# Ordering GpSimd's expert gathers by twos: input rows of two slots, then output rows of the two

## Chip, cores and metric

The kernel runs on one core of one Trainium2 chip. The metric is the device time of one execution in microseconds.

## What is computed

One encoder block over 16 meta tokens and 256 tokens of width 2048, in float32: a state-space mixer and a windowed attention in parallel, merged, and then a feed-forward layer of 16,384 single-neuron experts (PEER). The change touches the last part alone. For each token, 8 heads choose 16 experts each:

```
eidx = e1 * PEER_KEYS + e2                       # 16 experts per token and head
gate = softmax(sc)
u = take(u_emb, eidx)                            # input rows, 2048 floats each
a = einsum('cd,chkd->chk', h, u)
w = gate * gelu(a)
v = take(v_emb, eidx)                            # output rows, 2048 floats each
out = einsum('chk,chkd->cd', w, v)
```

## The kernel before

Everything up to the choice of experts takes the first 700 us. From there the expert stage runs, and the engines work on it side by side.

The 256 tokens are two tiles of 128, and the 8 heads of a tile are four pairs of heads, so there are 8 pairs (PAIRS). A pair has 32 picks (PICKS). For pick i of pair p, with the running number m = 32p + i, one **input gather** (`input_rows_of`, L660) fetches for each of the 128 tokens on the partitions the row of `u_tab` that the token chose, 8 KB a row and up to 1 MB in all. VectorE then multiplies it with the tokens and sums (L1741, one dot product for each pick). When a pair's 32 dots are done, the weights are made and turned (`weights`). The **output gathers** of the pair (`output_rows_of`, L679) take rows of `v_tab` by token, 128 rows for each of 32 slots, and TensorE sums them with the weights (`picked`, L2216). A pair's output gathers run one pair behind its input gathers.

Both kinds are indirect DMAs with a bounds check: experts of the last 36 key rows (XT) are not gathered but computed densely. Those blocks of both tables come over SP's own queue, and TensorE and VectorE handle them between the picks: turning and multiplying the input blocks (L2241, L2248) during about the first 110 picks after pair 0, then one-hot chunks and gates (L1699, L1701, L1723 on VectorE, L2274 on TensorE), then the output blocks (L2292).

The buffer `uv` has UV = 4 slots, each with a half for input rows and a half for output rows. An input gather of pick m waits until the dot of pick m-4 has freed its half (`s_dot`, `freed_by`). An output gather of pick m waits until TensorE's product of pick m-4 has freed the other half (`s_ex`). In the last pair both halves serve output rows.

GpSimd issues all gathers from one queue, in program order, with its waits in line. The loop at L683 sets that order: for each pair p and pick i the input gather of (p, i), then the output gather of (p-1, i). At the start of pair 1 the first four input gathers are issued ahead of the loop's own. Pair 0 has input gathers only, and the loop's ninth round (p = 8) has output gathers only.

Of the kernel before, what the change touches and what calls it, by code (L numbers as in the profile page):

```python
# [75 lines left out]
def build(nc, W, keys, par, bw, cw, meta, x, gffn, gfin, u_tab, v_tab, out):  # L76
    top = ExitStack()
    with top:
# [38 lines left out]
        ybT = sbt(mix, "ybT", [P, HEADS, SEQ])  # L117
        yT = sbt(mix, "yT", [P, CT, SEQ])
        _, wh3 = over(("to_wh3", [P, 6 * D - (KT * L + 10 * L + KVH * HD + (HEADS + CT) * SEQ)]), ("wh3", [P, 2, D]))
        gates = sbt(mix, "gates", [P, GATES * SEQ])  # L120
        with ExitStack() as its:
# [253 lines left out]
        def chosen(T, h):  # L375

            return CHOSEN.index((T, h))
# [48 lines left out]
        def input_place(m):  # L426

            k = m - TOPK
            if 0 <= k < TOPK and k % TWICE >= UV:
                return uv[:, m % UV, 1, :], s_vv[m % UV], k // TWICE  # L430
            uses = m // UV if m < TOPK else TOPK // UV + (k // TWICE if m < PICKS else TOPK // TWICE + (m - PICKS) // UV)
            return uv[:, m % UV, 0, :], s_u[m % UV], uses

        def freed_by(m):

            k = m - TOPK
            if m < TOPK + UV:
                return m - UV
            if m < TOPK + TWICE:
                return -1  # L440
            return m - TWICE if m < PICKS + UV else m - UV
# [159 lines left out]
        def _(pool):  # L601
# [43 lines left out]
            def input_rows_of(p, i):  # L645

                T, h, j = p // 4, 2 * (p % 4) + i // TOPK, i % TOPK
                m = PICKS * p + i
                if j == 0:
                    pool.wait_ge(s_eid, chosen(T, h) + 1)  # L650
                if p == 0 and i == 1:
                    pool.wait_ge(s_rows, TT)
                if p == 0 and i == 2:
                    pool.wait_ge(s_wdone, RING + W_PQ + 2)
                if p == 0 and i == TOPK + UV:
                    pool.wait_ge(s_sq2, 1)
                rows_to, landed, _ = input_place(m)
                if freed_by(m) >= 0:
                    pool.wait_ge(s_dot, UV + freed_by(m) + 1)
                pool.indirect_dma_start(rows_to, None, u_tab,  # L660
                                        bass.IndirectOffsetOnAxis(ap=eid[:, p, i:i + 1], axis=0),
                                        bounds_check=E0 * NK - 1, oob_is_err=False).then_inc(landed, 16)

            def output_rows_of(p, r):

                m = PICKS * p + r
                if r == 0:
                    pool.wait_ge(s_eT, turned(p))
                rows_to, landed, _ = output_place(m)
                if m < UV:  # L670
                    pool.wait_ge(s_dot, PICKS + m + 1)
                elif m < LAST + UV:
                    pool.wait_ge(s_ex, m + 1)
                elif m < LAST + TWICE:
                    pool.wait_ge(s_dot, m - LAST - UV + PICKS * PAIRS + 1)
                else:
                    pool.wait_ge(s_ex, m - UV + 1)
                last = (NK if m < UV or LAST + UV <= m < LAST + TWICE else E0) * NK - 1
                pool.indirect_dma_start(rows_to, None, v_tab,  # L679
                                        bass.IndirectOffsetOnAxis(ap=eidT[:, p, tokens_of(p, r):tokens_of(p, r) + 1], axis=0),  # L680
                                        bounds_check=last, oob_is_err=False).then_inc(landed, 16)

            for p in range(PAIRS + 1):  # L683
                for i in range(PICKS):
                    if p == 1 and i == 0:
                        for r in range(UV):
                            input_rows_of(p, r)
                    if p < PAIRS and not (p == 1 and i < UV):
                        input_rows_of(p, i)
                    if p:  # L690
                        output_rows_of(p - 1, i)
                    if p == 0 and i == 8:
                        pool.wait_ge(s_wdone, RING + W_PQ + 3)
                        pool.memset(zd[:, :, :], 0.0).then_inc(s_zero, 1)
# [1721 lines left out]
```

## Time and profile before

| what | value |
|---|---|
| device time, median of 3 | 1921.96 us (1919.48 to 1923.14) |
| the profiled execution's own time | 1921.12 us |
| span of the profiled execution | 1919.2 us |
| TensorE's mean granted clock | 0.943 |
| TensorE / VectorE / GpSimd busy | 91% / 67% / 49% of the span |
| moved by the DMA engines | 608.83 MB, of it 435.04 MB in GpSimd's queue |

The span is the time from the first to the last instruction; the execution's own time holds a little around it. Busy shares are averages over stages with different limits, so the stretches have to be read one by one. The DMA row gives the mean busy share of the core's 16 DMA engines. A granted clock of 1.00 is 2.4 GHz and one of 0.50 is 1.2 GHz.

### The profile page before, as it was taken

How to read it: one execution, taken by the hardware profiler on the slowest of the kernel's cores; microseconds unless marked ns; L12 is line 12 of the kernel's file. 1: busy time of each engine (PE TensorE's matmuls, PEld its weight loads, DVE VectorE, ACT ScalarE, POOL GpSimd, SP SyncE). 2: the span in 40 equal slices, each digit the busy share in tenths (PEclk: the TensorE clock that was granted, in tenths of full speed). 3: DMA queues.
4: the chain of work that ended last, by engine and by line, in shares of the span. 5: the costliest groups of instructions: out<-in, count | busy, mean ns of one | idle time of the engine just before them, and what ended most of it. 6: DMA issues, size and time to landing. Idle time of an engine off the chain costs nothing.

```text
span 1919.2 us, 32065 instructions
## 1 busy us (share of the span) xinstructions
PE 1749.0 (91%) x12662; PEld 1176.8 (61%) x12662; DVE 1277.3 (67%) x2472; ACT 524.2 (27%) x1005; POOL 936.5 (49%) x712
## 2 busy tenths in 40 slices
PE   6999989999999999989898898987999898989966
PEld 5988878888999888856565565654444232223310
DVE  4536688887455458988687787878999454444521
ACT  6623646555544431122322322232000000000010
POOL 2022223332153004766765566666788675645562
PEclk9999999999999999989999999999556999999987
DMA  4478879998655759999999999999999999999998
GB/s 191 161 172 187 184 164 206 202 211 188 238 177 195 268 193 335 381 403 415 403 411 389 380 396 381 411 398 378 393 366 359 406 411 413 405 412 411 384 382 330
DMA packets 127126, 608.83 MB, mean 317 GB/s; under 512 B 33182, under 2 KB 33182, under 8 KB 62110
## 3 DMA queue, kind: packets, MB, share of 16 engines
q0 software_dynamic: 96768, 435.04, 63.6%
q1 hardware_dynamic: 30224, 171.96, 24.5%
q8 instruction: 90, 1.47, 0.3%
q14 instruction: 44, 0.35, 0.1%
HBM read 759.15 MB, written 2.10 MB: 397 GB/s over the span
## 4 chain that ended last, share of the span: by engine, by line
PE 42%; DMA 32%; DVE 12%; issue 8%; POOL 5%; ACT 1%; POOLq 0%; DVEq 0%; SPq 0%; ACTq 0%
DMA uv<-v_tab,eidT 19%; DMA uv<-u_tab,eid 11%; DVE uv L1741 5%; PE ps L1875 5%; PE ps L2248 4%; PE ps L2216 4%; POOL uv L660 3%; PE ps L1792 3%; PE ps L1793 3%; PE ps L1794 3%; PE ps L1880 2%; POOL uv L679 2%; PE ps L1882 2%; PE ps L1881 2%; PE ps L2292 2%
## 5 line engine op out<-in xcount | busy, mean ns | idle before, releaser
L1741 DVE CUSTOM_DVE_ANT_0 uv<-uv,xn 128x2048 f32<-128x2048 f32 x256 | 585.9, 2293 | 297.2 <-DMA uv<-u_tab,eid 269.5
L679 POOL DMA_INDIRECT uv<-v_tab,eidT x256 | 435.7, 1702 | 182.6 <-PE ps L2216 100.9
L660 POOL DMA_INDIRECT uv<-u_tab,eid x256 | 321.9, 1257 | 351.6 <-DVE av L1741 158.1
L2216 PE MATMUL ps<-uv,late 128*32 128x512 f32 x2048 | 316.8, 697 | 125.9 <-DMA uv<-v_tab,eidT 119.5
L2248 PE MATMUL ps<-h2T,ring 128*128 128x256 f32 x1152 | 279.1, 386 | 0.0
L2248 PEld LDWEIGHTS ps<-h2T,ring 128*128 128x128 f32 x1152 | 212.7, 195 | 26.6 <-issue 2.5
L2216 PEld LDWEIGHTS ps<-uv,late 128*32 128x32 f32 x2048 | 46.3, 115 | 267.0 <-DMA uv<-v_tab,eidT 205.2
L1046 ACT ACTIVATE ring<-ps 128x512 f32<-128x512 f32 x144 | 85.8, 596 | 316.4 <-PE ps L2241 266.9
L1155 DVE TENSOR_TENSOR low_ring<-ring,wh 128x2048 fp32r<-128x2048 f32 x43 | 101.1, 2353 | 74.9 <-ACT wh L714 74.8
L628 POOL DMA_DIRECT2D parts<-W x80 | 70.3, 879 | 152.5 <-ACT parts L832 128.1
L624 POOL DMA_DIRECT2D parts<-W x80 | 47.6, 596 | 170.1 <-PE ps L1882 104.1
L1019 ACT ACTIVATE ga<-av,st 128x16 f32<-128x16 f32 x16 | 4.9, 306 | 451.4 <-DVE av L1741 451.4
L1880 PE MATMUL ps<-hH,parts 128*128 128x256 f32 x400 | 123.7, 309 | 1.6 <-DMA parts<-W 1.6
L2241 PEld LDWEIGHTS ps<-prm,ring 128*128 128x128 f32 x544 | 61.2, 143 | 90.5 <-issue 87.1
L714 ACT ACTIVATE wh<-ring 128x2048 fp32r<-128x2048 f32 x44 | 84.4, 1917 | 116.0 <-PE ps L1794 80.4
L1875 PE MATMUL ps<-xn,ring 128*128 128x256 f32 x480 | 112.2, 383 | 1.9 <-ACT gates L860 1.8
L1881 PE MATMUL ps<-hLx,parts 128*128 128x256 f32 x400 | 112.1, 280 | 0.0
L1882 PE MATMUL ps<-hH,parts 128*128 128x256 f32 x400 | 112.1, 280 | 0.0
L1875 PEld LDWEIGHTS ps<-xn,ring 128*128 128x128 f32 x480 | 88.4, 190 | 15.3 <-ACT gates L860 3.4
L2175 PE MATMUL ps<-h2T,ring 128*128 128x256 f32 x416 | 91.9, 379 | 1.2 <-ACT prm L1068 1.2
L2274 PEld LDWEIGHTS ps<-sct,h2T 128*128 128x128 bf16 x768 | 55.6, 150 | 60.9 <-issue 34.2
L2241 PE MATMUL ps<-prm,ring 128*128 128x128 f32 x544 | 89.6, 288 | 0.0
(373 smaller groups left out, 3149.0 us busy)
## 6 DMA issues: line engine op xcount, KB each, us to landing
ring<-W SPq DMA_DIRECT2D x61, 1024.0 KB
parts<-W POOLq DMA_DIRECT2D x160, 320.0 KB, 5.5
ring<-v_tab SPq DMA_DIRECT2D x36, 1024.0 KB
ring<-u_tab SPq DMA_DIRECT2D x34, 1024.0 KB
ring<-W SPq DMA_DIRECT2D x40, 384.0 KB, 5.4
xn<-x SPq DMA_DIRECT2D x4, 1024.0 KB, 8.1
uv<-u_tab,eid POOLq DMA_INDIRECT x256
uv<-v_tab,eidT POOLq DMA_INDIRECT x256
```

Of the source, the lines that this page charges most:

```text
L660: pool.indirect_dma_start(rows_to, None, u_tab, bass.IndirectOffsetOnAxis(ap=eid[:, p, i:i + 1], axis=0), bounds_check=E0 * NK - 1, oob_is ...
L679: pool.indirect_dma_start(rows_to, None, v_tab, bass.IndirectOffsetOnAxis(ap=eidT[:, p, tokens_of(p, r):tokens_of(p, r) + 1], axis=0), bou ...
L1155: nc.vector.tensor_tensor(low_ring[:, n % RING, :], ring[:, n % RING, :], high_slot(n), ALU.subtract).then_inc(s_low, 1)
L1741: nc.vector.tensor_tensor_reduce(rows_in, rows_in, xn[:, T, :], 1.0, 0.0, ALU.mult, ALU.add, av[:, p % 2, i:i + 1]).then_inc(s_dot, 1)
L1875: nc.tensor.matmul(dst, whole(t)[:, k, :], hX[:, k, :], start=(k == 0), stop=False)
L1880: nc.tensor.matmul(dst, wh[:, m, :], hH[:, k, META:L], start=False, stop=False)
L1881: nc.tensor.matmul(dst, wh[:, m, :], hLx[:, k, :], start=False, stop=False)
L1882: ins = nc.tensor.matmul(dst, wl[:, m, :], hH[:, k, META:L], start=False, stop=(k == 2 * PART - 1))
L2175: ins = nc.tensor.matmul(ps[:, 4 + q % 2, 0:SEQ], w[:, k, :], h2T[:, k, :], start=(k == 0), stop=(k == KT - 1))
L2216: ins = nc.tensor.matmul(ps[32 * n:32 * n + 32, j, :], zd[:, p % 2, 32 * q:32 * q + 32], rows_in[:, n * 512:(n + 1) * 512], start=(p == 4 ...
L2241: ins = nc.tensor.transpose(ps[:, 4 + n % 2, k % 4 * P:(k % 4 + 1) * P], input_tile(i)[:, k * P:(k + 1) * P], ident)
L2248: ins = nc.tensor.matmul(ps[:, 6 + (i - 1) % 2, 0:SEQ], ring[:, 2 + (i - 1) % 2, k * P:(k + 1) * P], h2T[:, k, :], start=(k == 0), stop=(k ...
```

## The change

The loop now issues input gathers by twos. At each even pick of a pair from 1 on, the input gathers of picks i and i+1 are issued, then the output gather of pick i; at the odd pick only the output gather is issued. The order in GpSimd's queue goes from u(i), v(i), u(i+1), v(i+1) to u(i), u(i+1), v(i), v(i+1), where u stands for an input gather of pair p and v for an output gather of pair p-1. In pair 0 the loop is as it was, and in pair 1 the twos begin at pick 4, behind the four that are issued first. Waits, slots and semaphores are the same.

```diff
                     if p < PAIRS and not (p == 1 and i < UV):
-                        input_rows_of(p, i)
+                        if p and i % 2 == 0:
+                            input_rows_of(p, i)
+                            input_rows_of(p, i + 1)
+                        elif p == 0:
+                            input_rows_of(p, i)
                     if p:
                         output_rows_of(p - 1, i)
```

## Rows read from the trace of the kernel before

**Rows 1.** The page: busy totals, then DMA share and GB/s in 40 slices.
```profile
PE 1749.0 (91%) x12662; PEld 1176.8 (61%) x12662; DVE 1277.3 (67%) x2472; ACT 524.2 (27%) x1005; POOL 936.5 (49%) x712
...
DMA  4478879998655759999999999999999999999998
GB/s 191 161 172 187 184 164 206 202 211 188 238 177 195 268 193 335 381 403 415 403 411 389 380 396 381 411 398 378 393 366 359 406 411 413 405 412 411 384 382 330
```

**Rows 2.** The page's chain that ended last, by line, in shares of the span.
```profile
DMA uv<-v_tab,eidT 19%; DMA uv<-u_tab,eid 11%; DVE uv L1741 5%; PE ps L1875 5%; PE ps L2248 4%; PE ps L2216 4%; POOL uv L660 3%; PE ps L1792 3%; PE ps L1793 3%; PE ps L1794 3%; PE ps L1880 2%; POOL uv L679 2%; PE ps L1882 2%; PE ps L1881 2%; PE ps L2292 2%
```

**Rows 3.** Busy time of each engine by stretch, with clock and DMA.
```profile
core 0: us, PE busy (x) PEld busy (x) DVE busy (x) ACT busy (x) POOL busy (x), PEclk, DMA share, GB/s
...
830.00:1000.00 170.00, 157.23 (x929) 100.36 (x928) 130.03 (x247) 46.44 (x81) 115.82 (x79) 0.98 1.01 409
1000.00:1200.00 200.00, 176.22 (x1004) 114.32 (x1000) 154.98 (x323) 53.84 (x92) 119.89 (x84) 0.97 0.98 387
...
1360.00:1465.00 105.00, 95.81 (x822) 49.52 (x821) 104.83 (x205) 2.38 (x5) 86.97 (x52) 0.50 0.98 375
1465.00:1495.00 30.00, 27.57 (x216) 10.06 (x218) 20.35 (x29) 0.31 (x1) 23.91 (x14) 0.85 0.95 350
1495.00:1790.00 295.00, 263.17 (x2378) 86.00 (x2372) 140.94 (x138) 1.23 (x4) 174.79 (x121) 0.99 1.01 410
1790.00:1830.00 40.00, 38.71 (x368) 13.07 (x363) 21.73 (x19) 4.15 (x11) 26.32 (x19) 1.00 0.96 372
```

**Rows 4.** The page's groups: GpSimd's two kinds of gather.
```profile
L679 POOL DMA_INDIRECT uv<-v_tab,eidT x256 | 435.7, 1702 | 182.6 <-PE ps L2216 100.9
L660 POOL DMA_INDIRECT uv<-u_tab,eid x256 | 321.9, 1257 | 351.6 <-DVE av L1741 158.1
```

**Rows 5.** GpSimd in order of time: start, duration, what, idle before it.
```profile
1362.82 2.82 POOL L679 DMA_INDIRECT uv<-v_tab,eidT  x1 [0.30 <-issue]
1365.94 1.04 POOL L660 DMA_INDIRECT uv<-u_tab,eid  x1 [0.30 <-PE ps L2216]
1367.29 1.90 POOL L679 DMA_INDIRECT uv<-v_tab,eidT  x1 [0.30 <-issue]
```

**Rows 6.** VectorE's dot products in the same microseconds, in order of time.
```profile
1358.01 2.28 DVE L1741 CUSTOM_DVE_ANT_0 uv<-uv,xn 128x2048 f32<-128x2048 f32 x1
...
1362.48 2.29 DVE L1741 CUSTOM_DVE_ANT_0 uv<-uv,xn 128x2048 f32<-128x2048 f32 x1
...
1366.04 2.28 DVE L1741 CUSTOM_DVE_ANT_0 uv<-uv,xn 128x2048 f32<-128x2048 f32 x1
```

**Rows 7.** GpSimd near 1611 us, in order of time.
```profile
1611.73 1.00 POOL L660 DMA_INDIRECT uv<-u_tab,eid  x1 [2.20 <-DVE av L1741]
```

**Rows 8.** VectorE near 1609 us, in order of time.
```profile
1608.64 2.29 DVE L1741 CUSTOM_DVE_ANT_0 uv<-uv,xn 128x2048 f32<-128x2048 f32 x1 [2.59 <-DMA uv<-u_tab,eid]
```

**Rows 9.** GpSimd from 1472 to 1492 us, in order of time.
```profile
1477.31 2.21 POOL L660 DMA_INDIRECT uv<-u_tab,eid  x1 [0.31 <-issue]
...
1485.67 2.88 POOL L660 DMA_INDIRECT uv<-u_tab,eid  x1 [0.30 <-issue]
```

**Rows 10.** L1741 from 1495 to 1790 us: durations (ns), idle until, times.
```profile
L1741 DVE CUSTOM_DVE_ANT_0 uv<-uv,xn x60: 2284/2293/2357, 1497.1 to 1787.2; 128x2048 f32<-128x2048 f32 x60
...
  DMA uv<-u_tab,eid: 146.6, 56
```

**Rows 11.** The chain in order of time: gathers, from issue to landing.
```profile
1488.85 10.09 DMA uv<-v_tab,eidT
1508.92 19.09 DMA uv<-u_tab,eid
...
1833.88 9.23 DMA uv<-v_tab,eidT
```

**Rows 12.** The same chain near its end: TensorE's dense output groups.
```profile
1819.85 3.43 PE ps L2292 x32
...
1824.14 3.43 PE ps L2292 x32
```

## Prediction

> **What bounds the kernel now.** I read the page's totals first. The expert stage begins near 704 us, and from about 800 us on the row of DMA digits is 9 in nearly every slice and the row under it stays near 400 GB/s, while VectorE is busy 67% and GpSimd 49% over the span [rows 1]. The chain by line then names two transfers ahead of everything else: the gathers of output rows with 19% and those of input rows with 11% of the span [rows 2]. So the question for the change is whether the DMA engines always have work queued, and I cut the stage into stretches for that [rows 3]. The reader is to see three kinds. In 830 to 1000 and in 1495 to 1790 the DMA share is 1.01 at 409 and 410 GB/s: transfers set the pace. In 1360 to 1465 VectorE is busy 104.83 of 105 us and the DMA carries only 375 GB/s: VectorE sets the pace, with 52 gathers on GpSimd, 26 of each kind, so 4.04 us a pick. In three stretches something leaks: 1000 to 1200 (387 GB/s), 1465 to 1495 (350) and 1790 to 1830 (372, TensorE busy 38.71 of 40). All of the change's effect, if any, has to appear as more or fewer unqueued DMA microseconds in stretches of the last kind, since the bytes stay the same.
>
> **The change, part by part.** Nothing is removed or added: 256 gathers by L660 and 256 by L679 remain, with the same rows, slots and semaphores. What moves is the order in GpSimd's queue. In pair 1 picks 4 to 31 and in pairs 2 to 7 all 32 picks go by twos, which is (28 + 6 x 32) / 2 = 110 times: the odd slot's input gather is issued ahead of the even slot's output gather. SP's queue is untouched. Only GpSimd's instructions wait behind GpSimd's.
>
> *GpSimd's own time.* The means are 1257 ns for an input and 1702 ns for an output gather [rows 4], together 2.96 us a pick against a pick of 4.04 to 4.9 us. An issue that starts while no dot product (L1741) runs takes 1.00 to 1.05 us; one that starts inside a dot ends 0.87 us after the dot: the output issued at 1362.82 ends at 1365.64, the dot started at 1362.48 ends at 1364.77; the next pair of rows gives 0.87 again (1369.19 after 1368.32) [rows 5, 6]. Which kind of gather catches the dot will change, the sum per pick won't, because each dot can catch one issue only. Term: 0. Bounds: if one more issue in each pair were caught, 110 x 1.9 us of GpSimd time would be added (2.9 us, a caught input at 1485.67 in [rows 9], less 1.0), which is under 1 us a pick, and 2.96 + 0.95 = 3.9 us is still under 4.04. So it stays hidden by the transfers and by VectorE, though barely in the VectorE stretch.
>
> *The added wait.* An even output gather (even slot m) waited for its own slot's product four picks back. Now it also sits behind the odd input gather, which waits for the dot m-3, one dot later than the even input's dot m-4. Behind it in GpSimd's queue stand the odd output gather and the next inputs; TensorE's product of the even slot waits for it in the end.
>
> In the transfer-paced stretches (830 to 1000, 1495 to 1790) I go through one cycle of two picks, 2 x 4.9 = 9.8 us. VectorE waits for input rows 56 times for 146.6 us in 60 picks [rows 10], and GpSimd issues the next input 0.80 us after the dot that frees the slot (1611.73 against 1608.64 + 2.29) [rows 7, 8]. In the new order the transfers are queued u, u, v, v, so they also land so: two inputs about a quarter of the cycle, 2.4 us, apart, then two outputs. The dot m-3 then ends about 2.4 us after the dot m-4, just when the even output's product is running (it needs its own rows first, which now land after both inputs). The four slots come free in nearly the order in which GpSimd asks for them. The cost is some lateness: the even input, released at the end of its dot, meets the next dot at once and ends about 0.87 us after that one, some 2 us later than now. What covers it is the queue: landing takes 19.09 us in this stretch, but 9.23 and 10.09 us where the queue is thin [rows 11], so some 9 us of every landing is waiting behind other transfers. A gather issued 2 to 4.5 us late still joins a queue that is not empty. TensorE needs 4.29 us a pick where nothing holds it (its dense groups start at 1819.85 and 1824.14, the product between them) [rows 12], under 4.9, and so takes two outputs that land close together without falling back: the second is done 4.3 us after the first, and the next pair is due 9.8 us after. Term: 0. Bounds: 0 below, and above what the leaking rival gives.
>
> In the VectorE-paced stretch dots start 4.47 and 3.56 us apart in turn [rows 6]. Laid out on these rows: the even input keeps its place (1365.94); the odd one waits for the dot that ends at 1368.32 and starts at 1369.12, 0.4 us earlier than in the old order; the even output starts at 1370.42, where the next dot is due at 1370.51. If it slips in, it ends 2.2 us later than now (1371.4 against 1369.19); if not, 4.5 us later (1373.7), and then the next even input is pushed 2.2 us back too. VectorE has a slot's input free for 4 x 4.04 = 16.2 us, of which the dot takes 2.29 and release and issue 2.2, so 11.7 us remain for landing; 2.2 us less is 9.5, between the 9.23 and the 10.09 of the thin queue [rows 11]. The shift happens once and is not repeated, as each loop closes on its own dots. Term: 0; bounds 0 and +2.2 us. I take 0, as the nearest row of a thin queue, 9.23, fits.
>
> At 1465 to 1495 VectorE comes out of the one-hot chunks, its dots follow each other at once, and the inputs issued among them take 2.21 and 2.88 us [rows 9]. That stretch may go either way by at most what leaks in it, 30 x (1 - 350/410) = 4.4 us; I take 0. In the tail (from 1830) there are no inputs left and the order is the old one: 0.
>
> Of the lock between VectorE and GpSimd the Trainium skill says (SBUF — State Buffer, "SBUF: two separate sides") that whichever instruction starts first keeps the port and the other blocks until its end. Half of that is in the trace: the caught gather ends after the dot. The other half is not: the gather started at 1365.94 runs to 1366.98 across the start of the next dot at 1366.04, and that dot lasts 2.28 us as the others do [rows 5, 6]. By the row the sum is 0, by the rule it is the third rival's.
>
> The profiled execution took 1921.12 us around its span of 1919.2, 0.8 us under the median of 1921.96. The sum of the terms is 0, so I predict 1922 us.
>
> **The rivals.**
>
> *The queue leaks more (slower).* Where the DMA share is under 1, the gathers arrive in a queue already short, and the even output held behind the dot m-3 leaves it empty. Place: 1000 to 1200, 1465 to 1495, 1790 to 1830. They leak now 200 x (1 - 387/410) = 11.2, 4.4 and 40 x (1 - 372/410) = 3.7 us, 19.3 in all. Half as much again is 9.7 us: 1932 us; twice as much, 1941. It decides from the point at which the delay (2.2 to 4.5 us) is longer than the queueing part of a landing (landing less 9.2 us). For it: GpSimd now serves each slot within 0.8 to 1.2 us after its dot, so the old order leaves almost nothing to win and the new one can lose. Against it: with 19 us landings the margin is twice the delay.
>
> *The grouping closes leaks (faster).* The odd input no longer waits behind an even output that waits for TensorE. Where TensorE is what is late (1790 to 1830, and parts of 1000 to 1200), inputs run ahead and the queue is fuller. Half of the 19.3 us won: 1912 us. Against it: VectorE frees the input slots and [rows 5, 7] show inputs already issued as soon as that happens.
>
> *A dot is blocked (slower).* If two issues in a row straddle the start of a dot and the dot waits for them, the VectorE stretch grows by 0.9 us for each of 13 pairs: 12 us, 1934 us. The unmoved dot at 1366.04 speaks against it. The skill's rule named above would have it so.
>
> **How the numbers follow.** A difference under 0.2% (3.8 us) can't be told from no change here. Chances: the forecast (no change) 0.43, leaks more 0.31, a dot blocked 0.05, leaks closed 0.21. The leak cases of half the present size give 1932 and 1912; the range reaches somewhat over half on the slow side, since that holds more chance, and to 1910 on the fast one: 1910 to 1936. The likeliest case alone is 1918 to 1926. Faster 0.21, same 0.43, slower 0.36.
>
> **What would show it.** Right: the stretches 830 to 1000 and 1495 to 1790 keep a DMA share of 1.00 or more at 405 to 412 GB/s; the mean of input gathers rises and that of output gathers falls, with their sum near 2.96 us; VectorE stays over 99% busy for some 105 us in the one-hot stretch. Wrong: a GB/s figure under 400 in a stretch that had 409; new waits of L1741 for its rows inside 1360 to 1465; L679 waiting for the dots of L1741 in place of TensorE, with landings near 10 us; a dot longer than 2.3 us.

## The result, and the profile after

| | before | after |
|---|---|---|
| median of 11 runs each | 1923.14 us (1919.05 to 1925.77) | 1927.86 us (1923.24 to 1931.94) |
| ratio | | 1.0023, 95% interval 1.0014 to 1.0033 |
| profiled execution (span) | 1921.12 (1919.2) us | 1931.94 (1929.9) us |

The change makes the kernel slower by 0.23%. That is inside the stated range, but it isn't the forecast "no change": the interval excludes 1.000, and 1927.86 lies outside the 1918 to 1926 of the likeliest case. Of the 5.9 us between the forecast of 1922 and the result, 1.2 are the kernel before itself, whose median over 11 runs is 1923.14 where it was 1921.96 over three. The profiled execution of the new kernel is its slowest of 11, some 4 us over its median, so its rows can show where time is lost, and the ratio says how much.

The page after, with the rows that answer to [rows 1, 4]; in the new kernel L1745 is the dot, L2220 TensorE's product, L2296 the dense outputs:

```profile
span 1929.9 us, 32065 instructions
...
DMA  4577879988655759999999999999999999999998
GB/s 190 171 169 179 182 169 216 205 203 191 239 175 195 267 193 349 381 383 392 414 401 361 398 396 376 415 395 382 386 366 361 411 413 395 414 391 415 386 378 318
...
L679 POOL DMA_INDIRECT uv<-v_tab,eidT x256 | 386.9, 1511 | 259.9 <-PE ps L2220 162.5
L660 POOL DMA_INDIRECT uv<-u_tab,eid x256 | 358.0, 1398 | 299.6 <-DVE av L1745 117.6
```

Input gathers got slower to issue (1257 to 1398 ns) and output gathers faster (1702 to 1511), 2.91 us a pick together against 2.96. The loss isn't GpSimd's issuing. What moved is its idle time: the part ahead of output gathers that ended with TensorE went from 100.9 to 162.5 us.

The stretches after, which answer to [rows 3], columns as there:

```profile
830.00:1000.00 170.00, 158.17 (x902) 100.47 (x900) 125.74 (x239) 45.65 (x80) 105.72 (x76) 0.95 0.99 397
1000.00:1200.00 200.00, 178.39 (x1006) 114.72 (x1006) 156.31 (x326) 53.86 (x92) 118.05 (x85) 0.95 0.98 382
...
1360.00:1465.00 105.00, 98.41 (x846) 50.78 (x839) 104.82 (x203) 2.38 (x5) 86.05 (x51) 0.50 0.97 373
1465.00:1495.00 30.00, 23.79 (x153) 9.41 (x155) 22.64 (x34) 0.31 (x1) 22.81 (x15) 0.64 0.94 351
1495.00:1790.00 295.00, 269.36 (x2386) 87.60 (x2380) 138.88 (x137) 1.23 (x4) 167.33 (x119) 0.95 1.00 407
1790.00:1830.00 40.00, 39.98 (x376) 13.26 (x372) 18.59 (x18) 0.00 (x0) 29.50 (x18) 1.00 0.99 389
```

The first transfer-paced stretch fell from 409 to 397 GB/s, the second from 410 to 407. The VectorE stretch is as it was (104.82 of 105 us busy). The starts of four dots date the loss. First the kernel before (dots 41, 57, 177 and 256), then the one after:

```profile
855.20 2.29 DVE L1741 CUSTOM_DVE_ANT_0 uv<-uv,xn 128x2048 f32<-128x2048 f32 x1
...
924.77 2.29 DVE L1741 CUSTOM_DVE_ANT_0 uv<-uv,xn 128x2048 f32<-128x2048 f32 x1 [1.61 <-DMA uv<-u_tab,eid]
...
1468.51 2.28 DVE L1741 CUSTOM_DVE_ANT_0 uv<-uv,xn 128x2048 f32<-128x2048 f32 x1
...
1840.67 2.29 DVE L1741 CUSTOM_DVE_ANT_0 uv<-uv,xn 128x2048 f32<-128x2048 f32 x1 [0.85 <-DMA uv<-u_tab,eid]
```

```profile
854.32 2.29 DVE L1745 CUSTOM_DVE_ANT_0 uv<-uv,xn 128x2048 f32<-128x2048 f32 x1
...
928.33 2.29 DVE L1745 CUSTOM_DVE_ANT_0 uv<-uv,xn 128x2048 f32<-128x2048 f32 x1 [4.61 <-DMA uv<-u_tab,eid]
...
1473.18 2.29 DVE L1745 CUSTOM_DVE_ANT_0 uv<-uv,xn 128x2048 f32<-128x2048 f32 x1
...
1849.31 2.29 DVE L1745 CUSTOM_DVE_ANT_0 uv<-uv,xn 128x2048 f32<-128x2048 f32 x1
```

The difference goes -0.9, +3.6, +4.7, +8.6 us: 4.4 us between the first two of these dots, 1.1 over the next 120 picks, 4.0 from the end of the one-hot stretch on. These are two single executions, and such steps are only in part the change's. Four of the kernels below (e4, e7, e8, e9) have the old order from 830 to 1000; in their profiles the dots 41 to 57 fall 1.1 to 1.9 us behind the kernel before as well, and the stretch carries 402 to 406 GB/s. From 1495 to 1790 the old order gives 408 to 410 GB/s (e5, e8, before). What does stand clear of this scatter is the number of gathers in flight, below.

What happens is best seen in 1495 to 1790. The first row is from the waits of the kernel before, the second from those after; then what GpSimd's input issues waited for, before (two rows) and after (one).

```profile
POOL uv L679 <- PE ps L2216: 20.2, 16, 3.3
```
```profile
POOL uv L679 <- PE ps L2220: 75.4, 29, 5.2
```
```profile
POOL uv L660 <- DVE av L1741: 49.6, 18, 3.9
POOL uv L660 <- PE ps L2216: 20.5, 7, 4.4
```
```profile
  DVE av L1745: 10.1, 4
```

GpSimd's queue is now held at the output gathers by TensorE (75.4 us in 29 waits, where it was 20.2 in 16), and no longer at the input gathers by VectorE's dots: when an input's turn comes, its slot is already free. One such case, TensorE first (start, duration, idle before), then GpSimd:

```profile
1584.67 1.07 PE L2220 MATMUL ps<-uv,late 128*32 128x512 f32 x8 [0.16 <-issue]
...
1593.39 1.93 PE L2220 MATMUL ps<-uv,late 128*32 128x512 f32 x8 [4.22 <-DMA uv<-v_tab,eidT]
1595.10 5.53 PE L2296 MATMUL ps<-ring,hs 128*32 128x512 f32 x32
1600.46 1.03 PE L2220 MATMUL ps<-uv,late 128*32 128x512 f32 x8
```

```profile
1602.32 1.00 POOL L679 DMA_INDIRECT uv<-v_tab,eidT  x1 [5.17 <-PE ps L2220]
1603.63 1.00 POOL L660 DMA_INDIRECT uv<-u_tab,eid  x1 [0.30 <-issue]
1604.94 1.90 POOL L660 DMA_INDIRECT uv<-u_tab,eid  x1 [0.30 <-issue]
```

TensorE waits 4.22 us for the first output of a pair. Towards the end of that wait its granted clock drops to the lower level (0.58 on average from 1593.5 to 1600): the product takes 1.93 in place of 1.07 us and the dense group 5.53 in place of 3.6. The second output of the pair had landed meanwhile and waits for TensorE, which comes to it 7.07 us after the first. Its slot frees at 1601.5, the odd output gather goes out at 1602.32, and behind it two input gathers, 5.1 and 4.2 us after the dots that freed their slots (for even inputs the kernel before has 1.6 us on average). The DMA engines carry less meanwhile; the same stretches of both kernels, before and after:

```profile
1593.50:1600.00 6.50, 5.91 (x58) 1.88 (x52) 2.93 (x3) 0.00 (x0) 5.28 (x5) 1.00 0.98 388
1600.00:1620.00 20.00, 17.65 (x164) 5.73 (x160) 9.94 (x9) 0.31 (x1) 11.75 (x9) 1.00 1.02 418
```
```profile
1593.50:1600.00 6.50, 6.50 (x36) 1.54 (x40) 3.81 (x3) 0.00 (x0) 1.00 (x1) 0.58 0.97 372
1600.00:1620.00 20.00, 20.00 (x192) 6.61 (x188) 9.91 (x10) 0.31 (x1) 14.57 (x8) 1.00 0.97 379
```

From the semaphore updates of each slot one can work out how many gathers are in flight (issue ended, last of the 16 engines' updates not yet in), sampled every microsecond, and how a slot's cycle of 19.6 us is spent. From 1495 to 1790 the mean in flight fell from 6.0 to 5.4, from 830 to 1000 from 5.2 to 4.7; kernels with the old order there have 5.9 to 6.0 and 5.1 to 5.3. Even inputs are in flight 13.1 us in place of 14.7; the lost time lies between the end of the dot and the next issue (2.9 in place of 1.6). Odd outputs are in flight 12.0 in place of 14.3, and wait 3.8 us for TensorE after landing in place of 0.4.

### The profile page after: what moved, and what is told of

Read it like the earlier page. It is cut to its first block, busy times and chain, and to the rows that moved or that the text cites. A ratio compares the mean times of both kernels' runs of the same rounds, so it can differ in the third digit from the quotient of the medians.

```text
span 1929.9 us, 32065 instructions
## 1 busy us (share of the span) xinstructions
PE 1764.8 (91%) x12662; PEld 1181.7 (61%) x12662; DVE 1275.7 (66%) x2472; ACT 523.9 (27%) x1005; POOL 924.1 (48%) x712
## 4 chain that ended last, share of the span: by engine, by line
PE 52%; DMA 26%; DVE 9%; issue 7%; POOL 4%; ACT 1%; POOLq 0%; ACTq 0%; DVEq 0%; SPq 0%
DMA uv<-v_tab,eidT 21%; PE ps L2179 5%; PE ps L2220 5%; PE ps L2296 5%; PE ps L2252 5%; PE ps L1879 4%; DVE uv L1745 3%; PE ps L1796 3%; PE ps L1797 3%; PE ps L1798 3%; POOL uv L660 2%; DMA parts<-W 2%; PE ps L1884 2%; PE ps L1886 2%; PE ps L1885 2%
## 5 line engine op out<-in xcount | busy, mean ns | idle before, releaser
L1745 DVE CUSTOM_DVE_ANT_0 uv<-uv,xn 128x2048 f32<-128x2048 f32 x256 | 583.7, 2292 | 306.5 <-DMA uv<-u_tab,eid 269.3
L679 POOL DMA_INDIRECT uv<-v_tab,eidT x256 | 386.9, 1511 | 259.9 <-PE ps L2220 162.5
L660 POOL DMA_INDIRECT uv<-u_tab,eid x256 | 358.0, 1398 | 299.6 <-DVE av L1745 117.6
L2220 PE MATMUL ps<-uv,late 128*32 128x512 f32 x2048 | 322.4, 709 | 129.0 <-DMA uv<-v_tab,eidT 126.6
L2220 PEld LDWEIGHTS ps<-uv,late 128*32 128x32 f32 x2048 | 48.7, 116 | 262.2 <-DMA uv<-v_tab,eidT 189.7
```

Source lines behind the costliest of these rows:

```text
L660: pool.indirect_dma_start(rows_to, None, u_tab, bass.IndirectOffsetOnAxis(ap=eid[:, p, i:i + 1], axis=0), bounds_check=E0 * NK - 1, oob_is ...
L679: pool.indirect_dma_start(rows_to, None, v_tab, bass.IndirectOffsetOnAxis(ap=eidT[:, p, tokens_of(p, r):tokens_of(p, r) + 1], axis=0), bou ...
L1745: nc.vector.tensor_tensor_reduce(rows_in, rows_in, xn[:, T, :], 1.0, 0.0, ALU.mult, ALU.add, av[:, p % 2, i:i + 1]).then_inc(s_dot, 1)
L2220: ins = nc.tensor.matmul(ps[32 * n:32 * n + 32, j, :], zd[:, p % 2, 32 * q:32 * q + 32], rows_in[:, n * 512:(n + 1) * 512], start=(p == 4 ...
```

## The experiments

Theory A: grouped landings make TensorE's waits fewer and longer, and slots are held while it catches up. Theory B: the even output held behind the odd input's dot is what costs. Theory C, formed after the second batch: whatever shortens the time that slots spend in flight costs, since the DMA engines leak more the fewer gathers are queued. Each batch is compared with runs of the kernel before on its own chip. "In flight" is counted as above, in one profiled execution of each kernel. The diffs are against the kernel before and are shortened: the guards for pair 0, for the first four picks of pair 1 and for the ninth round are left out.

| run | ratio (95%) | in flight 830-1000 | in flight 1495-1790 |
|---|---|---|---|
| before | | 5.2 | 6.0 |
| the change | 1.0023 (1.0014 to 1.0033) | 4.7 | 5.4 |
| e1 twos, odd pick swapped | 1.0046 (1.0031 to 1.0061) | 4.6 | 5.5 |
| e2 fours | 1.0259 (1.0232 to 1.0285) | 4.1 | 4.4 |
| e3 outputs first | 1.0112 (1.0095 to 1.0128) | 4.9 | 5.3 |
| e4 twos in pairs 6, 7 | 1.0012 (1.0003 to 1.0021) | 5.3 | 5.7 |
| e5 twos in pairs 1 to 3 | 1.0012 (0.9999 to 1.0026) | 4.8 | 6.0 |
| e6 inputs lead by one | 0.9992 (0.9981 to 1.0003) | 5.5 | 6.0 |
| e7 fours in pairs 6, 7 | 1.0059 (1.0037 to 1.0081) | 5.1 | 4.5 |
| e8 three column groups left out | 1.0000 (0.9987 to 1.0014) | 5.1 | 5.9 |
| e9 e7 and e8 together | 1.0057 (1.0042 to 1.0071) | 5.1 | 4.7 |
| e10 an output slot less | 1.0140 (1.0116 to 1.0165) | 3.8 | 4.2 |
| e11 an input slot less | 1.0145 (1.0122 to 1.0167) | 3.8 | 4.2 |
| e12 inputs lead by two | 1.0034 (1.0022 to 1.0046) | 4.6 | 5.8 |

**e1: twos without the added hold.**
```diff
-    input_rows_of(p, i)
-    output_rows_of(p - 1, i)
+    if i % 2:
+        output_rows_of(p - 1, i)
+        input_rows_of(p, i)
+    else:
+        input_rows_of(p, i)
+        output_rows_of(p - 1, i)
```


> Order from pair 1 on: u(i), v(i), v(i+1), u(i+1) for even i. Transfers are again grouped by twos (u u v v), but no output gather waits behind a second input's dot. Theory A (grouped landings make TensorE's waits fewer and longer, its granted clock falls after each, slots are held while it catches up): like the change, +2 to +7 us, with several waits of TensorE over 3 us and clock dips in 1495 to 1790. Theory B (the even output held behind the dot m-3 is what costs): as before, within 2 us, dips as before (none to one in that stretch).

1930.48 us against 1921.07. The transfers are still grouped u u v v, no output stands behind the input of a later pick, and it loses at least as much as the change. So the loss doesn't need the added hold of theory B, on which my slower rival rested; e6 below has the hold without the grouping. But e1 also puts the odd inputs behind the output of their own pick, as e3 does with all inputs, and e3 loses far more. What e3 loses by does not show in e1, TensorE's waits for turned weights from 830 to 1830 (36.2 us in e3, 4.6 before):

```profile
PE ps L2222 <- DVE late L1659: 6.2, 4, 2.5
```

**e2: groups of four.**
```diff
-    input_rows_of(p, i)
+    if p and i % 4 == 0:
+        for r in range(i, i + 4):
+            input_rows_of(p, r)
```


> Order u x4, then v x4: the first output of a group now waits for the dot m-1, three dots later than in the kernel before, and landings come in fours. Theory A: TensorE's waits get longer still and the cost grows to +15 to +60 us. Theory B: the cost grows with the hold, three dots against one, so +10 to +15 us. If the small loss of the change were only a shift of the pipeline and no leak: +5 us or less.

1970.22 us against 1921.07, +49 us: the loss grows eleven times with twice the group. In flight falls to 4.4. The first output of a group also stands three dots later here, so how much of the 49 us is grouping and how much is hold isn't told by this run.

**e3: outputs first.**
```diff
-    input_rows_of(p, i)
     output_rows_of(p - 1, i)
+    input_rows_of(p, i)
```


> Alternation kept, but in each pick the output gather is issued ahead of the input gather: v(i), u(i). An output no longer waits behind its own pick's input. Theory B: less hold than before, so 0 to 4 us faster. Theory A: landings alternate as before, so within 2 us of before, and clock dips as few as before. A slowdown over 4 us would speak against both.

1942.63 us, +21.6 us: a loss that neither theory had, and by the expectation it speaks against both. Over 830 to 1830 the waits of TensorE for the turned weights (L1653) rise from 4.6 us before to 36.2:

```profile
PE ps L2216 <- DVE late L1653: 4.6, 3, 2.5
```
```profile
PE ps L2216 <- DVE late L1653: 36.2, 6, 8.5
```

At each pair's start the weights need the last dots of the pair before and come after the first dot of the new one. Issued first, the first output of a pair has landed 5.5 to 7.6 us before its product can start (pairs 1 to 6; 0.1 to 5.7 us before), and until then no output slot is freed. GpSimd's queue, and the inputs in it, stand with them. So the place of inputs relative to outputs has an optimum, and moving outputs ahead by half a pick is on its wrong side.

**e4 and e5: twos in a part of the pairs.**
```diff
-    input_rows_of(p, i)
+    if p >= 6:               # e5: if 1 <= p <= 3:
+        if i % 2 == 0:
+            input_rows_of(p, i)
+            input_rows_of(p, i + 1)
+    else:
+        input_rows_of(p, i)
```


> Twos in pairs 6 and 7 alone (from about 1525 us), alternation elsewhere. Both theories put about half of the change's +4.4 us here, +2 to +3 us, since this stretch is paced by transfers and the picks in the one-hot stretch came out unchanged. If the loss sits in the stage before 1000 us alone: 0.

> Twos in pairs 1 to 3 alone (about 815 to 1245 us). The change lost 4.4 us and twos in pairs 6 and 7 lost 2.3, so if the loss adds up by stretches this one loses 2 to 3 us (ratio near 1.0012). Theory C (grouping leaves fewer gathers in flight, and the DMA engines idle more where few are in flight) says so too; a ratio of 1.000 would put the rest of the loss elsewhere.

Ratios of 1.0012 each, 2.4 parts in a thousand together against the change's 2.3. So the loss may well add up by stretches, with nothing left for pairs 4 and 5 and the VectorE stretch, but the two intervals are wide (0.3 to 2.1 and -0.1 to 2.6 in a thousand) and e5's just reaches 1.000: a loss is shown for pairs 6 and 7 and likely for pairs 1 to 3.

**e6 and e12: inputs ahead, alternation kept.**
```diff
-    input_rows_of(p, i)
+    m = PICKS * p + i + 1    # e12: + 2
+    if m >= PICKS + UV and m < PICKS * PAIRS:
+        input_rows_of(m // PICKS, m % PICKS)
```


> From pair 1 on the order is u(i+1), v(i): strict alternation, but every output gather, odd and even, now stands behind the next pick's input gather and so behind the dot m-3. Theory B (that hold costs): twice the change's loss or more, +8 us and up. Theory A (only grouped landings cost): within 2 us of before, TensorE's waits over 3 us in 1495 to 1790 none. Since the outputs-first order lost 21 us at the pair boundaries by putting TensorE closer behind VectorE, theory A also allows 0 to 4 us faster here.

> Strict alternation with inputs two picks ahead: u(i+2), v(i). Lead one gave 0.9992 with 5.98 gathers in flight. Theory C: in flight stays near 6.0, so within 3 us of before, and a gain only as far as waits at the pair boundaries go. If the hold behind later dots mattered at all it would show here: the outputs stand behind the dot m-2, +5 us or more.

With a lead of one every output gather stands behind the dot m-3, exactly the wait that the change adds, and nothing is lost (0.9992; no gain can be told either). So that wait by itself is free; with alternation 6.0 gathers stay in flight. With a lead of two, behind the dot m-2, 0.34% is lost, 6.4 us by the medians. That is over the 3 us that theory C allowed, and the sign named beforehand for a hold that matters: one dot later it does, without any grouping. The stretches of e6 and of e12, 830 to 1000 and the VectorE stretch:

```profile
830.00:1000.00 170.00, 155.79 (x931) 99.68 (x929) 132.00 (x253) 46.14 (x81) 114.27 (x79) 1.00 1.01 413
...
1360.00:1465.00 105.00, 98.44 (x854) 51.69 (x853) 104.52 (x202) 2.68 (x6) 85.44 (x52) 0.50 0.98 373
```
```profile
830.00:1000.00 170.00, 154.68 (x881) 99.60 (x881) 133.68 (x258) 44.64 (x78) 119.90 (x78) 0.94 1.00 403
...
1360.00:1465.00 105.00, 96.35 (x832) 50.33 (x832) 102.10 (x197) 2.37 (x5) 81.63 (x51) 0.50 0.97 367
```

From 830 to 1000 e12 carries 403 GB/s in place of 413, with 4.6 gathers in flight in place of 5.5. In the VectorE stretch VectorE itself has to wait (102.10 of 105 us busy), 2.7 us of it for TensorE's one-hot products and not for rows.

**e7, e8, e9: is it TensorE's load?** e7 is fours in pairs 6 and 7, e8 and e9 leave out three of four column groups of the dense output products, without and with those fours, so a part of the output is missing.
```diff
-    for n in range(4):
+    for n in range(1):
         ins = nc.tensor.matmul(ps[32 * n:32 * n + 32, (0 if T else 4) + j, :], act_tile(k)...
```


> Groups of four (u x4, v x4) in pairs 6 and 7 alone. Fours everywhere lost 49 us; DMA rates of its stretches put about 12 to 20 us of it after 1525 us. All theories: +10 to +22 us. It is the reference for the run with TensorE lightened.

> The kernel before with three of four column groups of the dense output products left out on TensorE (that part of the output is missing); the loads and all gathers stay. TensorE then needs 1.05 + 0.8 us a pick from 1495 on in place of 4.3. If transfers set the pace there, the time falls by under 6 us, most of it from 1790 to 1830, where TensorE is busy 38.7 of 40 us.

> Fours in pairs 6 and 7, with TensorE lightened as in the run before (the same part of the output missing). Theory A (the loss is TensorE catching up after long waits while it holds slots): the loss against the lightened kernel shrinks to 0 to 5 us. Theory B (the hold behind VectorE's dots starves the queue whatever TensorE does): the loss against the lightened kernel stays as large as without the lightening, 10 us or more.

1936.53, 1923.70 and 1936.99 us against 1924.50: ratios 1.0059, 1.0000 (0.9987 to 1.0014) and 1.0057 (1.0042 to 1.0071). Read by the expectations this would clear TensorE (the fours cost 13.3 us with the lighter work, 12.0 without), but the edit didn't do what it was meant to. TensorE before, then in e9:

```profile
1583.11 3.62 PE L2292 MATMUL ps<-ring,hs 128*32 128x512 f32 x32
```

```profile
1629.09 3.60 PE L2297 MATMUL ps<-ring,hs 128*32 128x512 f32 x8
1634.50 1.07 PE L2221 MATMUL ps<-uv,late 128*32 128x512 f32 x8 [1.81 <-DMA uv<-v_tab,eidT]
```

Eight products take 3.60 us where the 32 take 3.62 (the 3.43 of [rows 12] end where the next product starts). The work was less, TensorE's time a pick was not, so e8 and e9 repeat the kernel before and e7. TensorE still starts a pick every 4.29 us. Whether these 4.29 us are needed for the loss stays open.

**e10 and e11: one slot less, no grouping.**
```diff
-    pool.wait_ge(s_ex, m + 1)
+    pool.wait_ge(s_ex, m + 2 if m < LAST else m + 1)
```
```diff
-    pool.wait_ge(s_dot, UV + freed_by(m) + 1)
+    pool.wait_ge(s_dot, UV + freed_by(m) + (2 if m >= PICKS + UV else 1))
```


> Order as before, strict alternation, but an output gather waits for the product three picks back in place of four, so one output slot less is ever in flight (except in the last pair). Theory C: about 5.3 gathers in flight from 1495 to 1790 in place of 6.0, and a loss at least as large as the change's: +4 to +15 us, with no grouping at all. If the grouping hurts in another way (two transfers from one table behind each other, or TensorE's longer waits and clock dips by themselves): within 2 us of before.

> The mirror of the run before: from pick 36 on an input gather waits for the dot three picks back in place of four. Theory C: about one gather fewer in flight and again +4 to +15 us; more where VectorE sets the pace (1360 to 1465), since there 9.5 us of landing have to fit into 3 x 4.04 us less 4.5 us of work: up to +25 us in all. If only output slots matter (because TensorE's late products hold them): within 2 us.

1949.90 and 1949.14 us against 1922.66: +27 us each, more than expected, and with 4.2 in flight where 5.3 was expected. The order is the old one, strictly alternating. Taking a slot of one kind brings down the other kind as well, to 2.1 or 2.2 each; both share GpSimd's queue. e10 from 830 to 1000 and from 1495 to 1790:

```profile
830.00:1000.00 170.00, 151.47 (x878) 95.63 (x879) 123.83 (x234) 44.16 (x77) 115.44 (x72) 0.97 0.97 384
...
1495.00:1790.00 295.00, 260.28 (x2288) 85.64 (x2284) 139.70 (x143) 0.92 (x3) 193.53 (x121) 0.97 0.99 398
```

So fewer gathers in flight cost bandwidth without any grouping: 384 and 398 GB/s where the kernel before has 409 and 410. Both runs lie well below the change's 5.4, so what 5.4 costs is not measured by them.

## Why the prediction was right and where it was wrong

- *The bound.* Right that transfers pace both long stretches. Wrong was what I drew from it, that any effect "has to appear" in the three leaking stretches: pairs 6 and 7, which run from about 1525 us on and so mostly in a stretch with a DMA share of 1.01, lose 0.12% of the time by themselves (e4). The first of my signs of being wrong came too, 397 GB/s in the stretch that had 409, though the old order itself gives 402 to 406 there in other profiles.
- *GpSimd's own time.* Right: 2.91 us a pick against the 2.96 forecast, with inputs catching the dots more often.
- *The added wait.* Right that the wait for the dot m-3 costs nothing (e6, 0.9992).
- *The VectorE stretch.* Right: dots 57 to 177 drifted by 1.1 us, and only one wait for rows, of 1.3 us, shows from 1360 to 1465 (none before). Of the two layouts the second came, in which the even output doesn't slip in before the next dot. In these rows after, it takes 2.83 us, the odd one 1.05; the dots start 8.02 us apart by twos, before 8.03:

```profile
1366.19 1.04 POOL L660 DMA_INDIRECT uv<-u_tab,eid  x1 [0.30 <-issue]
1367.54 2.83 POOL L679 DMA_INDIRECT uv<-v_tab,eidT  x1 [0.30 <-issue]
1370.66 1.05 POOL L679 DMA_INDIRECT uv<-v_tab,eidT  x1 [0.30 <-issue]
```
```profile
1367.20 2.28 DVE L1745 CUSTOM_DVE_ANT_0 uv<-uv,xn 128x2048 f32<-128x2048 f32 x1
...
1375.22 2.29 DVE L1745 CUSTOM_DVE_ANT_0 uv<-uv,xn 128x2048 f32<-128x2048 f32 x1
```

- *The transfer-paced stretches, term 0.* Wrong, and this is the step that failed. I wrote that "the four slots come free in nearly the order in which GpSimd asks for them" and that a gather 2 to 4.5 us late "still joins a queue that is not empty". The slots don't come free so: the second output of a pair waits until TensorE has done its 4.29 us of work (7.07 us after a clock drop), 3.8 us on average, and in GpSimd's queue two ready inputs stand behind its successor. The queue isn't empty, but it doesn't have to be: at 5.4 gathers in flight in place of 6.0 the DMA share is already 1.00 in place of 1.01. The term was 0; the whole change measures 4.7 us by the medians, 0.23%, and of it e4 puts 0.12% (0.03 to 0.21) on pairs 6 and 7.
- *That TensorE takes two close outputs "without falling back".* Right on average, wrong in what it hides. The number of TensorE's waits for output rows from 1495 to 1790 fell from 42 and 28 (its weight loads' and its products') to 15 and 10, but the longest product wait rose from 2.4 to 4.5 us, and its mean granted clock there from 0.99 down to 0.95.
- *The slower rival.* Its kind was right, a leakier queue; its mechanism (the hold) and its place were not. 1465 to 1495 and 1790 to 1830 didn't leak more (351 and 389 GB/s against 350 and 372), 1000 to 1200 a little (382 against 387), and its size of 9.7 us was twice the measured. The bounds of the range came from it and held; that they did, on a mechanism that the runs don't bear out, is in part luck.
- *A blocked dot.* Didn't come. The dots of 1360 to 1465 last 2284 to 2294 ns, and the gather started at 1366.19 runs to 1367.23, across the start of the dot at 1367.20, which takes 2.28 us. By the Trainium skill (SBUF — State Buffer, "SBUF: two separate sides"), when a VectorE operation with two SBUF inputs meets a GpSimd operation that reads SBUF, whichever starts first has the shared ports for its whole length and the other one blocks. In this trace that holds for gathers behind dots alone.

**What is shown and what isn't.** Shown: grouping costs, with or without the added hold (the change, e1); it costs in pairs 6 and 7 (e4), and likely as much in pairs 1 to 3 (e5, whose interval reaches 1.000); the added hold alone costs nothing (e6), one dot more does (e12); fewer slots, and so fewer gathers in flight, cost bandwidth alone (e10, e11). Only argued: that depth is the whole of the change's loss. At 5.5 in flight e1 loses twice what the change does at 5.4, so the count orders the large losses but not the small ones. The clock drops at TensorE's long waits come with the grouping in the trace; their share in the loss was not separated, nor could TensorE's load be. They don't order the losses either: from 1495 to 1790 the granted clock is 0.95 with the change, 0.98 in e1, which loses twice as much, and 0.99 in e11, which loses 1.45%. Whether two gathers from one table right behind each other cost something by themselves was not tested.

## What to carry to other kernels

With a single in-order queue of waits that feeds two consumers, try first the order in which slots come free; two ready gathers behind one that waits for a consumer are time out of flight. A DMA share near 1 doesn't mean that depth is free: here a tenth less in flight went with 0.2% and 30% less with 1.4%. Before trusting "it lands earlier or later but in the same total", ask what the second of two that land together waits for.

## What the runs showed that I had not expected

- TensorE's fp32 products of 32 columns overlap across the four column groups: 32 of them over four groups take 3.62 us, and the 8 of one group alone take 3.60 us (e9). Leaving out three groups saves nothing (e8, ratio 1.0000).
- TensorE's granted clock fell from 2.4 to 1.2 GHz at single waits of it between long busy stretches: after the one of 4.22 us the next dense group took 5.53 in place of 3.62 us.
- Issuing each output ahead of its input, a shift by half a pick, cost 21.6 us at the pair boundaries (e3), while a shift by one pick the other way cost nothing (e6) and one by two picks 0.34% (e12).
